# Hybrid block: attention gate by rounded parts, interleaved with features and scores, and the convolution's norm one block earlier

**Profiler page.** The page is one execution under the profiler, slowest core; times in us unless marked ns, Lnnn a source line. Parts: engine busy times, 40 slices in busy tenths (PEclk is TensorE's granted clock), DMA queues, the critical chain, the costliest instruction groups (busy, mean ns, idle before and its releaser), DMA issues.

```text
span 1513.9 us, 28557 instructions
## 1 busy us (share of the span) xinstructions
PE 1477.8 (98%) x10948; PEld 1055.0 (70%) x10948; DVE 752.7 (50%) x1252; ACT 575.4 (38%) x946; POOL 133.0 (9%) x116
## 2 busy tenths in 40 slices
PE   8999999999999999999999989999999999999997
PEld 8999978767598799999797856774444444444442
DVE  5555537464573765554799986772222212121223
ACT  5333353133352543333647596232222222222221
POOL 3200010100000000000278500000000000000000
PEclk9999999999999999999999999999999999999999
DMA  9955475310653395643956413569999987988995
GB/s 326 320 171 175 152 265 178 111 58 1 215 189 136 129 320 189 203 164 135 317 170 215 172 56 113 190 255 395 358 411 412 387 298 291 380 310 335 407 349 211
DMA packets 153774, 358.33 MB, mean 237 GB/s; under 512 B 12639, under 2 KB 59951, under 8 KB 147248
## 3 DMA queue, kind: packets, MB, share of 16 engines
q1 hardware_dynamic: 150704, 352.48, 63.9%
q0 software_dynamic: 1792, 3.09, 0.7%
q10 hardware_dynamic: 1152, 1.07, 0.2%
HBM read 581.99 MB, written 1.11 MB: 385 GB/s over the span
## 4 chain that ended last, share of the span: by engine, by line
PE 87%; DMA 4%; DVE 3%; ACT 3%; SPq 1%; issue 1%; ACTq 0%; DVEq 0%
PE bank L708 15%; PE bank L3303 12%; PE bank L667 8%; PE bank L3331 6%; PE bank L2367 6%; PE bank L1120 5%; PE bank L3232 4%; PE bank L3212 3%; PE bank L1941 3%; PE bank L1958 3%; PE bank L2352 2%; PE bank L1437 2%; PE bank L2379 2%; DMA ring<-in_w_exp_down 2%; PE bank L688 2%; DMA ring<-in_w_exp_gu 2%
## 5 line engine op out<-in xcount | busy, mean ns | idle before, releaser
L781 DVE TENSOR_TENSOR w_low<-ring,w_high 128x2048 fp32r<-128x2048 f32 x60 | 137.4, 2292 | 78.0 <-ACT w_high L746 78.0
L746 ACT ACTIVATE w_high<-ring 128x2048 fp32r<-128x2048 f32 x60 | 114.6, 1913 | 64.3 <-PE bank L667 59.2
L3331 PE MATMUL bank<-ring,arena 128*32 128x512 f32 x768 | 116.5, 593 | 0.4 <-ACT xT L3596 0.2
L3331 PE MATMUL bank<-arena 128*32 128x512 f32 x256 | 115.8, 593 | 0.0
L3303 PE MATMUL bank<-ring,xT 128*32 128x512 f32 x768 | 113.3, 592 | 2.3 <-DMA ring<-in_w_exp_gu 1.5
L3303 PE MATMUL bank<-ring,xn 128*32 128x512 f32 x768 | 112.9, 592 | 2.1 <-DVE xn L3527 1.3
L3533 DVE SCALAR_TENSOR_TENSOR arena<-bank,arena 128x256 f32<-128x256 f32 x32 | 15.5, 483 | 196.4 <-ACT arena L3605 196.4
L3303 PE MATMUL bank<-arena,xT 128*32 128x512 f32 x256 | 113.0, 592 | 0.0
L3303 PE MATMUL bank<-arena,xn 128*32 128x512 f32 x256 | 112.5, 592 | 0.0
L2611 DVE SCALAR_TENSOR_TENSOR bank<-arena,sm,bank 128x256 f32<-128x256 f32 x232 | 91.1, 480 | 0.0
L3605 ACT ACTIVATE arena<-bank 128x256 f32<-128x256 f32 x32 | 12.3, 384 | 206.7 <-PE bank L3303 206.7
(11 more groups left out here) (651 smaller groups left out, 3124.8 us busy)
## 6 DMA issues: line engine op xcount, KB each, us to landing
ring<-in_w_exp_gu SPq DMA_DIRECT2D x256, 512.0 KB
ring<-in_w_exp_gu SPq DMA_DIRECT2D x66, 1024.0 KB, 5.9
ring<-in_w_exp_down SPq DMA_DIRECT2D x128, 512.0 KB
arena<-in_w_exp_gu SPq DMA_DIRECT2D x128, 512.0 KB
ring<-in_w_exp_down SPq DMA_DIRECT2D x33, 1024.0 KB, 9.0
arena<-in_w_exp_down SPq DMA_DIRECT2D x64, 512.0 KB
ring<-in_w_in SPq DMA_DIRECT2D x42, 768.0 KB, 6.1
ring<-in_ffn_w_gate SPq DMA_DIRECT2D x21, 1024.0 KB, 7.0
```

The source lines that it names most:

```text
L746: ac.eng.activation(high[:], raw_piece(s, p), ACT.Copy).then_inc(high_set[p], 1)
L781: v.eng.tensor_tensor(low[:], raw_piece((base + a) % NS, p), high[:].bitcast(F32), ALU.subtract).then_inc(low_set[p], 1)
L3331: ins = mm(ps[6 + n][r, :], hidT[:, j, r], down_of(g, i)[:, j, n * 512:(n + 1) * 512], start=j == 0, stop=j == 1, skip_group_check=True)
```

**Old kernel.**

- median of 3 runs: 1516.43 us (1515.55 to 1516.8)
- the profiled execution: 1515.62 us, its span 1513.9 us
- mean granted TensorE clock: 0.998
- busy: TensorE, VectorE, ScalarE, GpSimd: 98%, 50%, 38%, 9%
- chain that ended last: PE, DMA, VectorE, ScalarE: 87%, 4%, 3%, 3%

**Task.**

```
proj = x @ w_in_2                      # (256,1024) @ (1024,7168): a, b, q, k, v, gate_conv, gate_attn
u    = a * sigmoid(b)                  # then 31 taps of a causal depthwise convolution, + bias
y_c  = silu(layer_norm(u)) @ w_pw2 + b_pw2
q, k = rope(rms_norm(q)), rope(rms_norm(k))        # 16 maps of 64 = 8 heads x 2
p    = softmax(q k^T / 8, causal)                  # per map
a    = p[map 0] - lam * p[map 1]                   # per head
y_a  = rms_norm(a @ v) * (1 - lambda_init)
y    = sigmoid(gate_conv) * y_c + sigmoid(gate_attn) * y_a
h    = h + gate1 * (y @ w_out)
```

**Modification.** Blocks 12 and 13 are cut into rounded halves (22 to 25) like the others. `gate_rows` multiplies one half by both token tiles, and its four calls are placed around the scores. The convolution goes to tokens before block 11; its layer norm follows at once, and its features come before those of q and k, whose evictions both go to VectorE. The silu is rounded by ScalarE after the exponentials of tile 0 and once all scores are read (it now lies where qT lay), and GpSimd makes its low part and the low parts of w_pw2's second half. The convolution's products are done by column half instead of by token tile. Weights of tile 1 are turned to keys after all four of them. The filler matmuls ahead of the convolution's features (`keep_busy`) are gone. Squares of attended tile 1 move from VectorE to ScalarE, and the gate product is in two halves.

```diff
-            for half in cut_halves[BY_VEC:-1]:
+            def half_part(half):
                 eng.wait_ge(half_high, half.number)
                 eng.tensor_tensor(half.low, half.cut(wide[half.block % NS], half.k),
                                   half.high.bitcast(F32), ALU.subtract).then_inc(pool_low, 1)
+            for half in cut_halves[BY_VEC:BY_POOL]:
+                half_part(half)
+            eng.wait_ge(silu_high_set, 1)
+            eng.tensor_tensor(silu_low[:], acc, silu_high[:].bitcast(F32), ALU.subtract)\
+               .then_inc(silu_low_set, 1)
+            for half in conv_halves[2:4]:
+                half_part(half)
...
+            def gate_rows(block, m, banks):
+                half = cut_halves[2 * block - 2 + m]
+                high, low = half_parts(half)
+                for t, b in enumerate(banks):
+                    for c in range(4):
+                        for i, (w, x) in enumerate(PAIRS):
+                            ins = mm(ps[b][:], x_parts[x][:, 4 * m + c, t * P:(t + 1) * P],
+                                     (high, low)[w][:, c, :], start=m == c == i == 0,
+                                     stop=m == 1 and c == 3 and i == 2, skip_group_check=True)
+                    if m:
+                        ins.then_inc(act_full, 1)
...
-            for block in range(8, 12):
+            for block in range(8, 11):
                 split_projected(to_act, block, x_parts)
             conv_to_tokens(1)
+            split_projected(to_act, 11, x_parts)
+            wait(ln_ready, 1)
+            to_features(to_act, lambda t: convT[:, t])
             wait(qk_ready, OF_Q)
             to_features(to_vec, lambda t: qk[:, t].rearrange("p m d -> p (m d)"))
             wait(qk_ready, OF_K)
-            to_features(to_act, lambda t: qk[:, T + t].rearrange("p m d -> p (m d)"))
-            wait(qkT_set, 2)
+            to_features(to_vec, lambda t: qk[:, T + t].rearrange("p m d -> p (m d)"))
+            banks = [to_act.fill() for _ in range(T)]
+            gate_rows(12, 0, banks)
+            wait(qkT_set, 1)
             scores(0)
+            gate_rows(12, 1, banks)
+            scores(1, slice(0, 2))
+            banks = [to_act.fill() for _ in range(T)]
+            gate_rows(13, 0, banks)
+            scores(1, slice(2, 4))
+            scores_read.left_by = (vec_full, to_vec.n)
+            gate_rows(13, 1, banks)
+            x_read.left_by = (act_full, to_act.n)
+            wait(silu_low_set, 1)
+            conv_product(0, 0)
+            conv_product(1, 0)
+            release.append((vec_full, to_vec.n))
             wait(bias_loaded, 32)
             for n in range(2):
                 b = to_act.fill()
                 mm(ps[b][:], gate1_rows[:].to_broadcast([P, P]),
                    bias_rows[:, n * 512:(n + 1) * 512], start=True, stop=True)\
                     .then_inc(act_full, 1)
-            to_features(to_act, lambda t: convT[:, t], (ln_ready, 1), 8)
-            scores(1)
-            scores_read.left_by = (vec_full, to_vec.n)
-            projected(to_act)
-            projected(to_act)
             soft_to_keys(0, to_vec)
-            turned0.append((vec_full, to_vec.n))
-            wait(silu_low_set, 1)
-            conv_product(0, 0)
+            conv_product(0, 1)
             values(0)
-            conv_product(0, 1)
+            conv_product(1, 1)
+            release.append((vec_full, to_vec.n))
             soft_to_keys(1, to_act)
             weights_read.left_by = (act_full, to_act.n)
-            conv_product(1, 0)
-            release.append((vec_full, to_vec.n))
             values(1)
             y_features(0)
-            conv_product(1, 1)
-            release.append((vec_full, to_vec.n))
...
-            vec_half(v, conv_halves[1])
-            wait(silu_high_set, 1)
-            tt(silu_low[:], acc, silu_high[:].bitcast(F32), ALU.subtract).then_inc(silu_low_set, 1)
             v.answer()
             weigh(0)
-            vec_half(v, conv_halves[2])
-            vec_half(v, conv_halves[3])
-            keys(0)
+            conv_part(0, 0)
+            conv_part(1, 0)
+            keys0()
             v.answer()
             weigh(1)
-            conv_part(0, 0)
             conv_part(0, 1)
+            vec_half(v, out_halves[0])
+            conv_part(1, 1)
             sub_norm(0)
             merged(0)
-            conv_part(1, 0)
-            vec_half(v, out_halves[0])
-            attended(1)
+            vec_half(v, out_halves[1])
             y_features(0)
-            vec_half(v, out_halves[1])
-            sub_norm(1)
-            conv_part(1, 1)
-            merged(1)
             for half in out_halves[2:4]:
                 vec_half(v, half)
+            sub_norm(1)
+            merged(1)
...
             exps(0)
+            wait(*scores_read.left_by)
+            f(silu_high[:], acc, ACT.Copy).then_inc(silu_high_set, 1)
+            for half in conv_halves:
+                act_half(a, half)
+            for n in range(2):
+                gates(n)
+            a.eng.sem_inc(gate_set, 1)
             exps(1)
-            wait(*turned0[0])
             for n in range(2):
-                gates(gate_attn, n)
-            a.eng.sem_inc(gate_set, 1)
+                b = mine.take()
+                evict(gate1[:, n * 512:(n + 1) * 512], ps[b][:])
+                a.eng.sem_inc(gate1_set, 1)
+            for half in out_halves[0:2]:
+                act_half(a, half)
             attended(0)
             head_norm(0)
...
-            for half in out_halves[0:2]:
+            for half in out_halves[2:4]:
                 act_half(a, half)
             attended(1)
             y_features(0)
-            act_half(a, out_halves[2])
             head_norm(1)
-            act_half(a, out_halves[3])
             y_features(1)
```

More of the change, by code:

```diff
@@ L2195, in hybrid @@
         qk_T0 = e
-        qT, e = carve(e, HEADS, S)
+        e += DC * S
         gate0, e = e, e + T * D
         assert e <= BIAS0
-        kT = []
         squares = xn[:, :, 512:].rearrange("p t (m d) -> p t m d", d=HD)
@@ L2204, in hybrid @@
         tap_rows = arena[0:TAPS + 3, qk0 + 2048:qk0 + 2048 + D]
-        tiles = [view(arena, 0, (MAPS, P)), view(arena, qk0, (MAPS, S))]
-        softT = xT[:].rearrange("p c s -> p (c s)").rearrange("p (b q) -> p b q", q=P)
+        x_place = xT[:].rearrange("p c s -> p (c s)")
+        norm_place = xn[:].rearrange("p t d -> p (t d)")
+        tiles = [norm_place.rearrange("p (m q) -> p m q", q=P), view(arena, qk0, (MAPS, S))]
+        softT = [view(arena, qk_T0 + D, (HEADS, P)),
+                 norm_place.rearrange("p (b q) -> p b q", q=P)]
+        qT = x_place.rearrange("p (h s) -> p h s", s=S)
+        kT = view(arena, 0, (HEADS, S))
         y_attn = view(arena, qk_T0, (T, D))
         gate_conv = view(arena, gate0, (T, D))
-        gate_attn = view(arena, 0, (T, D))
+        gate_attn = [view(gainb[1], 0, (T, 512)), view(arena, 0, (T, 512))]
         gate1 = gainb[0][:]
-        centred = view(arena, qk0, (D,))
+        centred = x_place[:, 0:D]
         scratch = [y_attn[:, 1], gate_conv[:, 0]]
-        silu_high = parts_at("hybrid_silu_high", "xn", 0, DC, S)
+        silu_high = parts_at("hybrid_silu_high", "xT", 0, DC, S)
         silu_low = parts_at("hybrid_silu_low", "arena", acc0, DC, S)
         silu_high_set, silu_low_set = sem("conv_silu_high_set"), sem("conv_silu_low_set")
-        out_places = [parts_at(f"hybrid_out_high{k}", "arena", qk0 + k * HALF, HALF)
-                      for k in range(2)]
+        out_place = parts_at("hybrid_out_high", "arena", qk0, HALF)
         convT = xn
@@ L2240, in hybrid @@
         pool_low = sem("gpsimd_half_low")
-        OF_Q, OF_LOW, OF_K = 1, 2, 3
-        BY_VEC = 2
+        OF_Q, OF_K = 1, 2
+        BY_VEC, BY_POOL = 2, 21
+        gate_rows_read = sem("attention_gate_first_rows_read")
         cut_halves, x_rest, conv_halves, out_halves = [], [], [], []
-        y_full, turned0 = [], []
-        scores_read, weights_read = Reads(), Reads()
+        y_full = []
+        scores_read, x_read, weights_read = Reads(), Reads(), Reads()
         y_high = parts_at("hybrid_y_high", "arena", qk_T0 - T * D, DC, S)
@@ L2307, in pe_part @@
             x_rest.append(ring_tail[(first + 3) % NS][:].rearrange("p (c s) -> p c s", c=DC))
-            kT.append(ring[(first + 3) % NS][:, TAIL:TAIL + HALF].rearrange("p (h s) -> p h s",
-                                                                            h=HEADS))
-            for k in range(22):
+            for k in range(26):
                 block = 1 + k // 2
@@ L2314, in pe_part @@
                                        places[k % 3], cut_halves[k - 3] if k >= 3 else None))
[L2316 to L2320, removed]
+            x_home = ring_tail[(first + 3) % NS]
+            for k, (place, left) in enumerate(((places[2], cut_halves[23]),
+                                               (places[0], cut_halves[24]),
```

(137 more changed lines are left out.)

**Outcome.** Change in run time: +0.82%.

The changed kernel takes 1529.45 us (median of 6 runs, 1528.85 to 1530.88) against 1516.95 us for the kernel before beside it: 12.5 us more, a ratio of 1.0082 (95% interval 1.0069 to 1.0095). Slower, where no change was forecast and 1520.0 us was the upper end of the range. The profiled execution took 1529.81 us, with a span of 1528.0 us and a mean granted clock of 0.991 (0.998 before).

What follows compares the result with a forecast made beforehand. TensorE was taken to set the pace: 12.8 us removed (gate, filler, old waits) against 2.3 + 2.8 + 7.4 = 12.5 us of new waits, so no measurable change; likeliest 1516.2 us, 8 times in 10 between 1511.0 and 1520.0 us.

Steps and rivals of the forecast that it cites:

- the 2.8 us that the forecast had: TensorE's wait ahead of the convolution's first product, put at 2.5 to 3 us and entered in the sum as 2.8 us.
- the balance that it had struck: Whole stage: 12.5 us of new TensorE waits against 12.8 us removed, leaving nothing that a measurement would show.
- slower: Outcome of the whole kernel, chance 0.22, beside 0.32 for faster and 0.46 for within 0.2%.
- The gate falls from 27.66 us to 22.2 us.: Float32 gate on TensorE, redone as 96 rounded products of 0.231 us each: 5.5 us less.
- The k features wait 2.3 us for banks.: TensorE's k features wait for banks that VectorE empties only after a half block's low part: about 2.3 us.
- The convolution's first product waits 2.5 to 3 us: After the last score, rounding and one low part take 8.0 us against 5.6 us of gate products: 2.5 to 3 us.
- The forecast's own 8.0 us: From the last score to the convolution's first product: rounded silu, two rounded halves, one low part, 3 x 1.9 + 2.3 us.
- Three w_out products follow as before, 17 us.: End of the stage: three w_out products on TensorE keep their old duration, 17 us.
- TensorE idles 7 to 7.5 us in the tail: After the last convolution product VectorE runs 20 us while TensorE has about 12.5 us of work: 7 to 7.5 us idle.
- The strongest way to the other side: If copies and silu parts come in time, the stage ends 5 us sooner, at 1511.3 us; faster had chance 0.32.
- the early waits: TensorE's waits at the k features, about 2.3 us, and at the convolution's first product, 2.5 to 3 us.
- What was expected of the run with the subtractions back and the filler: Gains add to about 1520 us: 5.7 us, plus 3 to 4 us from filler, the short first wait costing less clock.

**Why the prediction was wrong, and where it was right.**

The main cause of the 12.5 us: VectorE and GpSimd block each other. The change gave GpSimd the silu's low part and two low parts of weights at the very time when VectorE makes the two low parts that the convolution's first product needs. Each of these subtractions reads two operands in on-chip memory, and the two engines took turns, one whole instruction at a time: VectorE's two took 11.43 us instead of 4.49. TensorE waited 9.7 us instead of the 2.8 us that the forecast had. Without the blocking VectorE's two would have ended at 909.28 + 4.49 = 913.8 us, and TensorE, out of gate products at 911.1 us, would have waited 2.7 us: an estimate from the trace's rows, and what the forecast had. With the three subtractions put back on VectorE alone the wait was 3.9 us and the kernel took 1523.07 us, 6.9 us closer to the kernel before. With GpSimd's two subtractions of weights held back until VectorE had made its two, the wait was 5.4 us and the kernel took 1525.65 us, 4.3 us closer. The Trainium skill, "SBUF — State Buffer", section "Who interferes with whom", says that a VectorE instruction with two inputs in SBUF contends with a GpSimd instruction that reads SBUF, and that the later of the two is blocked until the other is done. The trace agrees: 4923 and 6584 ns for subtractions of 2.29 us.

The second cause is the clock. The forecast took every product at its old duration. In the two longest waits the granted clock fell to 0.50 and the products behind them ran slower. Filler matmuls in three waits, and nothing else, kept the clock at 1.00 there: the first two convolution products then took 13.09 us instead of 14.57, the stretch from the second tile's y features to the last w_out product 17.88 us instead of 20.33, and the kernel 1524.98 us, 5.0 us closer to before. The Trainium skill, "TensorE: Matmul & The Clock Gate", section "HAM oscillation", describes a kernel that waits between bursts of matmuls and begins each burst at the lower clock. The trace agrees for the waits of 9.7 and 4.3 us, behind which the products began at 0.50; behind the wait of 2.5 us they ran at 1.00.

With the subtractions back on VectorE and the filler together the kernel took 1519.65 us, 2.2 us above before (by the interval 0.6 to 3.5). So the forecast sum failed in two terms, and what is left is near the balance that it had struck. It had given "slower" a chance of 0.22, without a mechanism for it.

Point by point:

- "The gate falls from 27.66 us to 22.2 us." Nearly: three of the four half blocks measured 5.94, 5.75 and 5.71 us, so about 23 us in all, and some 4.7 us are gained instead of 5.5; the first of them ran partly at the lower clock.
- "The k features wait 2.3 us for banks." Measured 1.8 us.
- "The convolution's first product waits 2.5 to 3 us: three times 1.9 us on ScalarE and 2.3 us on VectorE behind the last score." This is the step that failed. It followed ScalarE's and VectorE's own orders and put GpSimd's subtractions at nothing, as if they ran beside VectorE's for free. Measured 9.7 us, with VectorE's two subtractions at 11.43 us. (The forecast's own 8.0 us less 5.6 us of gate products are 2.4, not 2.5 to 3 us.)
- "Three w_out products follow as before, 17 us." This failed too, like every product taken at its old duration: 18.36 us, because TensorE came out of the wait before them at the lower clock. The forecast had no term for that.
- "TensorE idles 7 to 7.5 us in the tail, where no convolution product covers VectorE's 20 us any more." Nearly: 1.3 us ahead of the second tile's values, 2.5 and 4.3 us, 8.1 in all.
- "The strongest way to the other side is that the early waits vanish, 1511.3 us." Of these two waits the one for banks stayed, at 1.8 us, and the one ahead of the convolution's product was the one that grew.

The gate's gain was real and was paid away in waits and in clock. Of 12.0 us by which the stage ends later in the two traces, 6.9 us (9.7 less 2.8) are the blocked subtractions and 3.9 us the clock (1.48 and 2.45 us by the two comparisons above). Of the remaining 1.2 us, 1.0 is clock again: the stretch behind the wait for the k features, up to the end of the first gate half, took 9.32 us at clock 0.82 in the changed kernel and 8.29 us at 1.00, after the same wait of 1.8 us, in the kernel with the subtractions back and the filler, neither of which touches it. The rest is within the small terms of the sum.

**What to carry to other kernels.**

Before work is moved from VectorE to GpSimd, look at what VectorE does in the same microseconds: the two-operand subtractions of this kernel were a sum there, not a maximum, and what TensorE waited for came behind the other engine's whole instruction. An instruction whose duration in a profile is far above its usual one, beside one on the other engine, may be blocked and not at work. A new wait of TensorE of some microseconds may cost a second time, by the clock behind it; a few filler matmuls in the wait test that in one run.

**What the runs showed of the hardware.**

- A very small instruction was blocked as well. In the run in which GpSimd's half blocks were held back, a VectorE instruction on 8 elements per partition took 4.13 us, up to the end of GpSimd's subtraction at 924.8 us (0.23 us in the changed kernel). A reduction of 4096 elements with one input was not touched: 4.41 us beside GpSimd's work in the changed kernel, and 4.41 us with GpSimd idle.
- Earlier in the changed kernel's stage GpSimd worked beside VectorE's convolution taps, which read one operand from PSUM, and neither was slowed (VectorE's and GpSimd's timelines; 0.40 us each, 4.6 us each):

```profile
849.83 7.53 DVE L2636 SCALAR_TENSOR_TENSOR bank<-arena,sm,bank 128x256 f32<-128x256 f32 x19
```

```profile
850.15 9.23 POOL L2283 TENSOR_TENSOR ring_low<-ring,ring_tail 128x2048 fp32r<-128x2048 f32 x2 [1.93 <-ACT ring_tail L615]
```

- A shorter wait can cost more clock. With the subtractions back on VectorE the wait was 3.9 us, not 9.7, but the same products behind it took 15.94 us instead of 14.57 (13.09 with filler). In both kernels the clock had fallen to 0.50 before the first product; behind the long wait it was back after 2.59 us of products (to 923.4 us), behind the short one only after 6.02 us (windows of that run, PE alone):

```profile
915.98:931.92 15.94, 15.94 (x53) 0.81 0.21 82
915.98:922.00 6.02, 6.02 (x12) 0.50 0.56 216
```

What was expected of the run with the subtractions back and the filler had supposed the opposite.

- The length of a wait alone did not decide whether the clock fell. In the changed kernel it fell after the 1.8 us wait for the k features and not after the 2.5 us wait ahead of the first w_out product; and after that same wait of 1.8 us it fell in three of the five new kernels' traces and stayed at 1.00 in two (GpSimd's half blocks held back; subtractions back together with filler). Why is not shown. The stretch behind the k features' wait in the changed kernel, the one behind the 2.5 us wait in it, and the first again in the kernel with the subtractions back and the filler (PE alone):

```profile
878.76:888.08 9.32, 9.31 (x42) 0.82 0.20 74
962.85:968.70 5.85, 5.84 (x24) 1.00 0.00 0
```

```profile
878.70:886.99 8.29, 8.14 (x42) 1.00 0.21 78
```
